# Pair-wise tiles for the query rows, rotation on unnormed rows, and fused row maxima in a two-layer encoder

### What does this kernel compute?

```python
# first layer (16 heads, 128 plain + 64 rotary columns per head)
h = rmsnorm(x, norm_g)
c_q, c_kv, k_r, gate = split(h @ w_in)                 # 512, 512, 64, 2048 columns
q = (rmsnorm(c_q, q_norm_g) @ w_uq).reshape(B, S, 16, 128 + 64)
q_n = rmsnorm(q[..., :128], qn_g)
q_r = rope(rmsnorm(q[..., 128:], qr_g), cos, sin)      # x1*cos - x2*sin, x2*cos + x1*sin
o = chunk_causal_attention(cat(q_n, q_r), cat(k_n, k_r), v) * silu(gate)
x = x + o @ w_o
# second layer (32 query heads, 4 key heads of 64; window of two chunks of 64; a sink per head)
q, gate = split(rmsnorm(x, norm_g) @ w_in)
s = rmsnorm(q) @ k.T * 64 ** -0.5 + alibi_bias         # masked outside the window
p = softmax(concat([s, sink]))[..., :-1]
x = x + (p @ v) * silu(gate) @ w_o
```

### Which lines change?

In the query stage a pair's rows now lie in three units of 192 columns: the own rows of each head, and one unit that holds the halo rows of both heads, 64 partitions each. Sums, norms, products and transposes go by units; the rotation takes the unnormed rows and the norm follows it; mean and epsilon are folded into the sums. The norm stands one block later. The weight ring's raw blocks have places of their own, so that a load waits until the low part of the block before is made. The root factors of x are spread and picked beside the first slab, in PSUM banks 0 and 1. In the second layer bias, maximum and sink are one operation per pair of heads, on negated scores, and the next scores wait for its last; the split of the last group's output goes to ScalarE and VectorE. The diff, cut:

```diff
@@ -90,10 +90,11 @@
 
     def load_early(self, sp, before=None):
 
-        held = before.depth if before is not None else 0
+        held = before.raw_depth if before is not None else 0
         for n in (*range(held, self.early), *range(min(held, self.early))):
             if n < held:
-                sp.wait_ge(before.used, max(m for m in range(len(before.blocks)) if m % held == n) + 1)
+                sp.wait_ge(before.lo_made if before.apart else before.used,
+                           max(m for m in range(len(before.blocks)) if m % held == n) + 1)
             self.start_load(sp, n)
...
-        self.ws = WeightStream(nc, "query_w", keep["ring"], blocks, 6, early=6, gains=gains)
+        self.ws = WeightStream(nc, "query_w", keep["ring"], blocks, 6, early=6, gains=gains, raw_depth=6)
...
+            ctx.enter_context(nc.sbuf_tensor("q_ring_place", [P, ws.raw_depth, PER_BLOCK * BANK], F32))
             ws.place(sb, sem)
...
-            q_rows = sb("q_rows", [P, TRIPLE, 2, SLABW])
+            q_rows = sb("q_rows", [P, TRIPLE, UNITS, QW])
...
-            r_head = sb("r_head", [P, TRIPLE, 2, 2, 2])
-            by_cos, by_sin = (sb(n, [P, 2, 2, ROPE]) for n in ("by_cos", "by_sin"))
+            q_squares = sb("squares", [P, SUB, LIVE])
+            c_raw = q_squares[:, :, :]
+            r_head = sb("r_head", [P, TRIPLE, 2, UNITS])
+            by_cos, by_sin = (sb(n, [P, UNITS, ROPE]) for n in ("by_cos", "by_sin"))
...
-            at(end_of[0] - 4, "diagonal", 0)
-            at(end_of[0] + 1, "spread", 0)
-            at(end_of[0] + 2, "pick", 0)
+            at(0, "diagonal", 0)
+            at(2, "spread", 0)
+            at(4, "pick", 0)
...
             for s, (kind, i, _, _, _) in enumerate(slabs):
                 if kind == "q":
                     at(end_of[s] + 1, "sum", i)
-                    at(end_of[s] + 2, "norm", i)
+                    at(end_of[s] + 3, "norm", i)
                     gate_at = next(end_of[z - 1] for z in range(s, len(slabs)) if slabs[z][0] == "gate")
                     at(gate_at + ((3, 5, 7) if i + TRIPLE < PAIRS_A + 1 else (4, 6))[i % TRIPLE], "turn", i)
...
-                nc.gpsimd.memset(q_rows[:, :, 1, :], 0.0).then_inc(consts_made, 1)
-                nc.gpsimd.memset(r_head[:, :, :, :, :].rearrange("p a b c d -> p (a b c d)"), 1.0).then_inc(consts_made, 1)
...
+                def multiply(i):
+
+                    pool.wait_ge(q_copied, i + 1)
+                    if i >= 1:
+                        pool.wait_ge(q_rotated, i)
+                    q = q_rows[:, i % TRIPLE, :, NOPE:QW]
+                    nc.gpsimd.tensor_tensor(by_cos[:, :, :], q, cos[:, :, :], ALU.mult).then_inc(q_products, 1)
+                    nc.gpsimd.tensor_tensor(by_sin[:, :, 0:HALF], q[:, :, HALF:], sin[:, :, 0:HALF], ALU.mult).then_inc(q_products, 1)
+                    nc.gpsimd.tensor_tensor(by_sin[:, :, HALF:], q[:, :, 0:HALF], sin[:, :, HALF:], ALU.mult).then_inc(q_products, 1)
+
                 def root(i):
+
                     pool.wait_ge(q_summed, i + 1)
-                    for kind_n, (a, b) in enumerate(kinds):
-                        r = r_head[:, i % TRIPLE, kind_n, :, :]
-                        nc.gpsimd.tensor_scalar(r, r, 1.0 / (b - a), EPS, ALU.mult, ALU.add).then_inc(rh_mean, 1)
-                    pool.wait_ge(rh_mean, 2 * i + 2)
-                    r = r_head[:, i % TRIPLE, :, :, :].rearrange("p a b c -> p (a b c)")
-                    nc.gpsimd.tensor_tensor(r, r, power[:, 0:8], ALU.pow).then_inc(rh_ready, 1)
-
-                def rotate(i):
-                    pool.wait_ge(r_normed, 2 * i + 2)
-                    if i >= 1:
-                        pool.wait_ge(q_rotated, 2 * i)
-                    q = [q_rows[0:rows, i % TRIPLE, n, :].rearrange("p (h c) -> p h c", h=2)[:, :, NOPE:QW] for n, rows in tiles]
-                    for n, rows in tiles:
-                        table = lambda a, lo, hi: over(a[0:rows, n, lo:hi], rows, 2, hi - lo)
-                        nc.gpsimd.tensor_tensor(by_cos[0:rows, n, :, :], q[n], table(cos, 0, ROPE), ALU.mult).then_inc(q_products, 1)
-                        nc.gpsimd.tensor_tensor(by_sin[0:rows, n, :, 0:HALF], q[n][:, :, HALF:], table(sin, 0, HALF), ALU.mult)\
-                            .then_inc(q_products, 1)
-                        nc.gpsimd.tensor_tensor(by_sin[0:rows, n, :, HALF:], q[n][:, :, 0:HALF], table(sin, HALF, ROPE), ALU.mult)\
-                            .then_inc(q_products, 1)
-                    for n, rows in tiles:
-                        pool.wait_ge(q_products, 6 * i + 3 * (n + 1))
-                        nc.gpsimd.tensor_tensor(q[n], by_cos[0:rows, n, :, :], by_sin[0:rows, n, :, :], ALU.add)\
-                            .then_inc(q_rotated, 1)
+                    r = r_head[:, i % TRIPLE, :, :].rearrange("p a b -> p (a b)")
+                    nc.gpsimd.tensor_tensor(r, r, power[:, 0:2 * UNITS], ALU.pow).then_inc(rh_ready, 1)
+
+                def add(i):
+                    pool.wait_ge(q_products, 3 * i + 3)
+                    nc.gpsimd.tensor_tensor(q_rows[:, i % TRIPLE, :, NOPE:QW], by_cos[:, :, :], by_sin[:, :, :], ALU.add)\
+                        .then_inc(q_rotated, 1)
 
                 pool.wait_ge(tables_made, 5)
                 for i in range(PAIRS_A):
-                    if i % TRIPLE == 0:
-                        root(i)
-                    rotate(i)
-                    if i + 1 < PAIRS_A and (i + 1) % TRIPLE:
-                        root(i + 1)
+                    multiply(i)
+                    root(i)
+                    add(i)
...
                 def turn(i):
-                    pe.wait_ge(q_rotated, 2 * i + 2)
-                    pe.wait_ge(n_normed, 2 * i + 2)
-
-                    pe.wait_ge(q_copied, 2 * last_below(i, min((i // TRIPLE + 1) * TRIPLE, PAIRS_A)) + 2)
+                    pe.wait_ge(q_normed, 2 * i + 2)
+
+                    pe.wait_ge(q_copied, last_below(i, min((i // TRIPLE + 1) * TRIPLE, PAIRS_A)) + 1)
                     if i >= 2:
                         pe.wait_ge(q_split, 2 * i - 2)
                     for rope, (a, b) in enumerate(kinds):
+                        to = banks[0:b - a, turn_bank(i) + rope, :].rearrange("p (y c) -> p y c", y=2)
+                        nc.tensor.transpose(to[:, :, 0:CHUNK], q_rows[:, i % TRIPLE, 2, a:b], ident[:, :])
                         for y in range(2):
-                            for t, first in ((1, 0), (0, CHUNK)):
-                                at = y * (BANK // 2) + first
-                                last = nc.tensor.transpose(banks[0:b - a, turn_bank(i) + rope, at:at + P],
-                                                           q_rows[:, i % TRIPLE, t, y * QW + a:y * QW + b], ident[:, :])
+                            last = nc.tensor.transpose(to[:, y, CHUNK:LIVE], q_rows[:, i % TRIPLE, y, a:b], ident[:, :])
                         last.then_inc(q_turned, 1)
...
-                    if k == 0 and kind == "gate" and i >= 1:
-                        pe.wait_ge(gate_added, i)
+                    if k == 0 and kind == "gate":
+                        if i == 0:
+                            pe.wait_ge(r_rows_made, 1)
+                            pe.wait_ge(rx_ready, 1)
+                        else:
+                            pe.wait_ge(gate_added, i)
...
-                            pe.wait_ge(c_added, 1)
                             pe.wait_ge(consts_made, MADE)
-                            nc.tensor.matmul(banks[:, 4, 0:LIVE], ones[:, :], x_diagonal[:, :], start=True, stop=True)\
+                            nc.tensor.matmul(banks[:, 0, 0:LIVE], ones[:, :], x_diagonal[:, :], start=True, stop=True)\
                                 .then_inc(x_spread, 1)
...
-                        for n, rows in tiles:
-                            nc.scalar.activation(q_rows[0:rows, i % TRIPLE, n, :], out[0:rows, n, 0:SLABW], ACT.Copy,
-                                                 scale=r_q[0:rows, n:n + 1]).then_inc(q_copied, 1)
+                        nc.scalar.activation(q_rows[:, i % TRIPLE, 0:2, :], out[:, 0, 0:SLABW].rearrange("p (h c) -> p h c", h=2),
+                                             ACT.Copy, scale=r_q[:, 0:1])
+                        for h in range(2):
+                            last = nc.scalar.activation(q_rows[h * CHUNK:(h + 1) * CHUNK, i % TRIPLE, 2, :],
+                                                        out[0:CHUNK, 1, h * QW:(h + 1) * QW], ACT.Copy, scale=r_q[0:CHUNK, 1:2])
+                        last.then_inc(q_copied, 1)
...
                 def sum_heads(i):
-                    dve.wait_ge(q_copied, 2 * i + 2)
-                    for n, rows in tiles:
-                        for h in range(2):
-                            for kind_n, (a, b) in enumerate(kinds):
-                                part = q_rows[0:rows, i % TRIPLE, n, h * QW + a:h * QW + b]
-                                last = nc.vector.tensor_tensor_reduce(
```

(89 more changed lines are left out.)

4 lines of the change are left out of this document (1 added, 3 removed).

### Where does the old version spend its time?

One profiled execution on the slowest core, in us unless ns is written; L12 is line 12 of the kernel. 1 busy time (PEld: TensorE's weight loads), 2 busy tenths in 40 slices (PEclk: granted clock), 3 DMA queues, 4 the chain that ended last, 5 costly groups with the idle time before them and its releaser, 6 DMA issues. The chain is left out here.

```text
span 963.1 us, 14553 instructions; the slowest of 8 cores (952.6 to 963.1 us)
## 1 busy us (share of the span) xinstructions
PE 863.0 (90%) x5546; PEld 786.2 (82%) x5546; DVE 596.6 (62%) x1007; ACT 541.8 (56%) x1120; POOL 287.7 (30%) x405
## 2 busy tenths in 40 slices
PE   5999968988795999999999999977999987889797
PEld 5999957977785999899999899966999865767565
DVE  3534356377784246555555656455779498998965
ACT  4455466456462465666555666553556566777553
POOL 0012230073933433224333223310112044632400
PEclk9999979899997999999999999997999999999999
DMA  8855366554451001000001004003688597889776
GB/s 211 241 189 179 128 183 191 147 177 147 131 171 45 23 25 43 23 22 24 22 23 45 23 23 132 23 22 110 208 263 294 153 292 255 258 251 296 221 205 210
DMA packets 42629, 135.51 MB, mean 141 GB/s; under 512 B 8000, under 2 KB 8448, under 8 KB 40896
## 3 DMA queue, kind: packets, MB, share of 16 engines
q1 hardware_dynamic: 42560, 134.58, 45.3%
HBM read 133.52 MB, written 1.05 MB: 140 GB/s over the span
## 5 line engine op out<-in xcount | busy, mean ns | idle before, releaser
L145 DVE TENSOR_TENSOR sl_second_w_lo<-ring,sl_second_w_hi 128x1024 fp32r<-128x1024 f32 x136 | 175.8, 1313 | 59.9 <-ACT sl_second_w_hi L131 59.1
L131 ACT ACTIVATE sl_second_w_hi<-ring 128x1024 fp32r<-128x1024 f32 x136 | 140.3, 1055 | 70.2 <-PE sl_banks L166 19.3
L164 PE MATMUL la_kv<-la_kv_w_hi,c_hi 128*128 128x256 f32 x512 | 150.4, 294 | 7.3 <-DVE la_kv_w_lo L145 7.3
L166 PE MATMUL la_kv<-la_kv_w_hi,c_lo 128*128 128x256 f32 x512 | 145.8, 285 | 0.0
L165 PE MATMUL la_kv<-la_kv_w_lo,c_hi 128*128 128x256 f32 x512 | 145.7, 285 | 0.0
L174 PE MATMUL q_banks<-x_both,q_query_w_hi 128*128 128x384 f32 x320 | 103.8, 391 | 8.6 <-DVE q_query_w_lo L150 8.6
L164 PEld LDWEIGHTS la_kv<-la_kv_w_hi,c_hi 128*128 128x128 f32 x512 | 98.8, 193 | 7.5 <-DVE la_kv_w_lo L145 7.5
L165 PEld LDWEIGHTS la_kv<-la_kv_w_lo,c_hi 128*128 128x128 f32 x512 | 98.9, 193 | 0.0
L166 PEld LDWEIGHTS la_kv<-la_kv_w_hi,c_lo 128*128 128x128 f32 x512 | 98.7, 193 | 0.0
L1077 POOL TENSOR_SCALAR la_r_k<-la_r_k 128x2 f32<-128x2 f32 x64 | 28.1, 439 | 202.2 <-ACT la_k_squares L1203 201.1
L175 PE MATMUL q_banks<-x_both,q_query_w_lo 128*128 128x192 f32 x320 | 84.6, 264 | 0.0
(11 more groups left out here) (266 smaller groups left out, 2313.5 us busy)
## 6 DMA issues: line engine op xcount, KB each, us to landing
ring<-in_b_in_blocks SPq DMA_DIRECT2D x64, 512.0 KB, 6.3
ring<-in_gate_blocks SPq DMA_DIRECT2D x32, 512.0 KB, 4.7
ring<-in_oa_blocks SPq DMA_DIRECT2D x32, 512.0 KB, 8.4
ring<-in_ob_blocks SPq DMA_DIRECT2D x32, 512.0 KB, 6.8
ring<-in_x_rows SPq DMA_DIRECT2D x8, 1024.0 KB, 6.3
ring<-in_ukv_blocks SPq DMA_DIRECT2D x16, 512.0 KB, 3.5
ring<-in_q_blocks SPq DMA_DIRECT2D x16, 384.0 KB, 3.2
ring<-in_x_tiles SPq DMA_DIRECT2D x5, 1024.0 KB, 9.4
```

What stands on the lines that cost most here:

```text
L131: self.nc.scalar.activation(hi, raw, ACT.Copy).then_inc(self.hi_made, 1)
L145: self.nc.vector.tensor_tensor(lo, raw, hi.bitcast(F32), ALU.subtract).then_inc(self.lo_made, 1)
L164: nc.tensor.matmul(to, a_hi, b_hi, start=clear, stop=False, skip_group_check=True)
L166: return nc.tensor.matmul(to, a_lo, b_hi, start=False, stop=last, skip_group_check=True)
```

### What were the times without the change?

| what | value |
|---|---|
| time, median of three runs | 965.6 us |
| profiled execution, time / span of its slowest core | 964.98 / 963.1 us |
| spans of the eight cores | 952.6 to 963.1 us |
| mean granted TensorE clock | 0.958 to 0.968 |
| PE busy | 863.0 us (90%) |
| VectorE, ScalarE, GpSimd busy | 596.6, 541.8, 287.7 us |

### Did it help?

The edit saved 4.0% of the run time.

The changed kernel takes 926.5 us (median of four runs, 925.8 to 927.2) against 964.9 us before (965.6 us with one run fewer). The ratio is 0.9595, 95% interval 0.9575 to 0.9615: 4% faster. The prediction was 944 us, range 932 to 957. Some medians hold one or two single runs in which at least two cores show a mean granted clock of 0.80 to 0.95 and which took over 10 us longer than the rest of their kernel; where that bears on a reading, the other runs are named too.

The account below looks back on a forecast made before the run. It took TensorE, busy 90% of the span, as the bound. Terms 13 + 4.6 + 4 + 4 + 2 + 2 + 1 - 3 = 27.6 us, 21 us net, took 965.6 to 944.6 us; predicted 944 us, 8 in 10 between 932 and 957.

Parts of the forecast that it names:

- Waits on rotated rows, 13 of 16.0 us back: Query stage: earlier rotation products, half the GpSimd operations and a later norm return about 13 of 16.0 us of TensorE waits.
- Sixteen transposes at 0.29 us, 4.6 us: Query stage: sixteen of 64 TensorE transposes go, at 0.29 us each, saving 4.6 us.
- Root factors in the first slab, 4 us: Query stage: first-slab root factors take away most of a 4.6 us TensorE wait, say 4 us.
- Earlier loads for the attention stage, 4 of 7.3 us: Attention stage's start: first weight blocks land before its barrier, rounding and splitting stay after it; 4 of 7.3 us saved.
- Clock, 2 us: Query stage: a granted clock that dips less beside fewer gaps may give 2 us more.
- Second layer, 3 us lost against 1 us gained: Second layer: later release of TensorE's next scores costs 3 us over seven waits; the last output split gains 1 us.
- 27.6 us summed, 21 us net, as some would come back as weight waits: Whole sum: terms give 27.6 us, cut to 21 us net because some returns as weight waits in the gate slabs.
- The feared limit by arriving weights: Query stage's gate slabs: arriving weights become the bound, only transposes, start factors and little more survive; about 955 us.
- waits on query weights: Query stage: of 8.6 us of TensorE waits for rounded weights, 2 us saved; the longest wait ends with the constants.

### Why was the prediction too slow?

The main cause of the outcome is the shorter lap of a head pair's rows on GpSimd and VectorE in the query stage. In its new form, three units of 192 columns instead of an own and a halo tile, a lap on GpSimd takes 5.6 us instead of 9.3 us, and TensorE no longer waits for rotated rows at all. With the whole row path of before put back into the changed kernel, the time rises from 926.5 to 949.4 us, by 22.9 of the 38.4 us. Of the other parts, taken back one at a time, the early root factors are worth 3.3 us, the second layer's edits 2.9 us, and the separate raw blocks nothing (926.2 us). These sum to 29.1 of 38.4 us; the parts overlap, so that taking back one alone shows less than it brought. Added up from the kernel before, they leave nothing over: the separate raw blocks alone bring 5.9 us (to 958.4 us), the root factors and the second layer's edits with them 9.0 us more (to 949.4 us), and the row path the last 22.9 us; the 0.6 us left lie between two measurements of the kernel before (964.9 and 964.3 us).

What the profiles of the slowest cores give for the query stage, which fell from 170.2 to 134.0 us: waits on rotated rows 16.0 us, on root factors 4.6 us, on query weights 8.6 - 5.6 = 3.0 us, together 23.6 us. Transposes: eight took 0.85 us on TensorE before (224.60 to 225.45 us) and six take 0.58 us now (196.76 to 197.34 us), 0.27 us in each of eight pairs, 2.2 us. Clock: the window lengths times the share below full clock sum to 18 x 0.15 + 23 x 0.15 + 29 x 0.06 + 33 x 0.05 + 36 x 0.05 = 11.3 us before and 18 x 0.18 = 3.2 us after, so 8.1 us, of which some may lie in idle time and be counted twice. That is 33.9 of 36.2 us. TensorE's own times bear it out: its idle time in the stage fell by 23.5 us and its busy time by 12.5 us, 10.3 us of which are the transposes and the clock.

Point by point:

- **Waits on rotated rows, 13 of 16.0 us back.** Right in kind and too small: all 16.0 us went. The reason was half right. It named the early start of the rotation products, the smaller number of operations and the norm's extra block. With the rotation put back behind the norm the kernel still took 925.1 us. With the norm one block earlier as well it has no such waits in its profile, taken in a run of 926.3 us, though its four runs reach up to 942.9 us. What is left is the number and shape of the operations.
- **Sixteen transposes at 0.29 us, 4.6 us.** Mis-sized. They follow each other at about 0.1 us, and by the timelines their going gave back 2.2 us; sixteen more in the changed kernel cost 1.3 us in the median (927.8 us). The profile page says that a matmul's end is modelled. By the Trainium skill (Perfetto Trace Analysis, Per-engine timelines) TensorE's reported end is estimated from the instruction's size and a delay for SBUF; the trace agrees, with rows of 0.27 us at a pitch of 0.1 us.
- **Root factors in the first slab, 4 us.** Right: with the factors put back behind the first slab the kernel took 929.8 us, 3.3 us more.
- **Earlier loads for the attention stage, 4 of 7.3 us.** Wrong: the step was that this stage's first weight blocks would now land before its start and so shorten TensorE's wait for them, and that wait is 7.0 us where it was 7.3 us. Its rows in the changed kernel show why:

```profile
...
268.43 0.81 ACT L849 ACTIVATE gate<-q_banks 128x768 f32<-128x768 f32 x1 [1.26 <-PE q_banks L176]
269.27 0.95 DVE L900 TENSOR_TENSOR gate<-gate,q_banks 128x768 f32<-128x768 f32 x1 [1.52 <-ACT gate L849]
...
271.25 0.84 ACT L854 ACTIVATE gate<-gate 128x768 f32<-128x768 f32 x1 [2.01 <-DVE gate L907]
...
273.00 2.00 ACT L132 ACTIVATE la_kv_w_hi<-ring 128x1024 fp32r<-128x1024 f32 x2 [0.91 <-PEq L1953]
274.09 1.22 DVE L146 TENSOR_TENSOR la_kv_w_lo<-ring,la_kv_w_hi 128x1024 fp32r<-128x1024 f32 x1 [2.88 <-ACT la_kv_w_hi L132]
...
275.37 0.58 PE L165 MATMUL la_kv<-la_kv_w_hi,c_hi 128*128 128x256 f32 x1 [6.98 <-DVE la_kv_w_lo L146]
...
```

  The gate's tail runs from ScalarE to VectorE and back until 272.1 us; the stage's end follows, then rounding and splitting. ScalarE starts to round at 273.00 us and waits for no load before it. A load that arrives earlier can't shorten that, and it was so in the kernel before, whose row names no load either:

```profile
...
308.70 2.00 ACT L131 ACTIVATE la_kv_w_hi<-ring 128x1024 fp32r<-128x1024 f32 x2 [1.23 <-PEq L1943]
...
```

- **Clock, 2 us.** This is the first of the terms that failed by size: about 8 us. The prediction took it for a by-product; but the gaps were spread over the whole stage, and five of its six windows ran at 0.85 to 0.95 of full clock. The granted clock was 0.50 from 167 to 173 us, behind the wait of 4.6 us for the root factors, and from 208 to 211, 259 to 262 and 300 to 303 us, behind three of the eight waits on rotated rows (2.0, 2.0 and 1.8 us). By the Trainium skill (TensorE: Matmul & The Clock Gate, HAM oscillation) a kernel in which TensorE waits for data between its tiles starts each next one at the lower clock; the trace agrees in part, with a granted clock of 0.94 to 0.95 where the waits were and 1.00 without them, but not behind every wait.
- **Second layer, 3 us lost against 1 us gained.** Wrong in sign: with that layer put back the changed kernel took 2.9 us more. The charge was too high: four fused operations take 1.1 us where three took 1.5 us, so the next scores are released 0.4 us later, and TensorE waits for them 6.4 us in all, against 4.7 us in the kernel before and 6.2 us with the old layer in the changed kernel. The gain was too low: the last output split gave back 4.1 - 2.1 = 2.0 us. Where the rest of the 2.9 us comes from stays open.
- **27.6 us summed, 21 us net, as some would come back as weight waits.** This is the step that failed most plainly. Nothing came back: TensorE's wait for query weights fell from 8.6 to 5.6 us. The feared limit by arriving weights did not appear at 200 to 237 GB/s in the stage's windows, though ScalarE's waits for loads had suggested it. With the raw blocks of before put back ScalarE waited 15.2 us for the gate's loads, TensorE only 6.0 us for query weights, and the kernel took 926.2 us: such waits were slack of an engine that runs ahead of TensorE.

The three last points, 6.6 us of discount, about 6 us of clock and 5 us in the second layer, make 17.6 us, nearly the whole distance from 944.6 to 926.5 us. The errors in the transposes and in the attention stage's loads went the other way, by 2.4 and 3.7 us; 3 us more of waits on rotated rows and 1 us more of waits on query weights than forecast made up for most of them.

What stays open: how much of the 22.9 us is owed to the smaller number of operations and how much to each being quicker. GpSimd's by-cosine product took 2.36 us on average before on 128 columns and takes 0.84 us now on 192. In the timeline the product of 199.95 to 202.39 us lies beside VectorE's norms and splits, which read two inputs, of 199.38 to 201.87 us, but no run took that alone away. Open too is how far the kernel with both the order and the place of the norm put back equals the changed one: two of its four runs say so (926.3 and 926.5 us), the two others took 940.1 and 942.9 us.

### What carries over to other kernels?

Where a serial side path feeds the bottleneck engine once per item, compare its lap (start to start on its busiest engine) with the pitch at which the bottleneck asks, and cut operations from the lap, as here by giving the half-filled rows of two heads one common tile; starting the path earlier is worth nothing once the lap fits. Price a removed TensorE gap at more than its idle time if the granted clock beside it is under 1.00, and a removed matmul at its pitch, not at its row's duration. And take off a sum for "it will come back elsewhere" only where a row shows the next limit within reach: waits of an engine that runs ahead aren't one.

### What did the runs show of the hardware?

- A GpSimd by-cosine product on 128 x 128 float32 took 2.4 us where the same operation on 64 rows took 0.5 us, and on 128 x 192 in the new form 0.84 us. The number of columns does not explain that.
- VectorE's norm of 128 x 384 took 803 ns on average in the changed kernel, where it runs while GpSimd rotates, and 548 ns with the rotation behind the norm. By the Trainium skill (GPSIMD Engine Reference, 1. Specifications) the two engines share their SBUF interfaces and contend where VectorE has two SBUF inputs; the two numbers agree, though no run isolates it.
- Transposes of 128 columns in a row start about 0.1 us apart at full clock (eight in 0.79 us, 265.53 to 266.32 us), while each has a row of 0.27 us.
- The granted clock fell to its lower level behind three of eight TensorE waits of 1.5 to 3.2 us, and not behind the longest of them, which ended at 291.4 us (1.00 from there to 295 us).
